# Attention on one core: the last values of a row behind the next row's first scores, raw transposes ahead of the last values

## The chip, the cores and the metric

The kernel runs on one core of a Trainium2 chip. The metric is the device time of one execution in microseconds (us). Four compute engines work side by side, each with its own list of instructions that it takes in order: TensorE (PE; its weight loads are shown apart as PEld), VectorE (DVE), ScalarE (ACT) and GpSimd (POOL). SyncE (SP) issues the DMA transfers. The engines wait for each other on semaphores only.

## The reference, cut to what matters

One decoder layer mixes differential attention and a linear recurrence. The change lies in the attention of the prompt (2048 tokens, 4 heads), which computes this:

```
s = einsum('bqhmd,bshmd->bhmqs', q, k) * A_DQK ** -0.5     # two score maps, m = 0, 1
s = where(k_pos <= q_pos, s, -inf)
p = softmax(s, axis=-1)
w = p[:, :, 0] - lam * p[:, :, 1]
o = einsum('bhqs,bshd->bqhd', w, v)
```

## The kernel before, in words

The program has three passes: projections and the recurrence, the attention of the prompt (`pass_attention`), then samples and output projection. Barriers part them, and only the second is touched.

The attention works in 64 **rows**. Row n is one head (n % 4) of one tile of 128 queries. The tiles come in the order `TILES`: 1, 3, 5, ... 15, then 14, 12, ... 0; tile i sees (i + 1) blocks of 128 keys. Rows 0 to 31 therefore grow (tile 15 has 16 blocks) and rows 32 to 63 shrink. A row is cut into chunks of up to 512 keys: one chunk in the tiles 0 to 3, four in the tiles 12 to 15.

The steps of a row, and the names used from here on:

- **raw transpose** (`prep`, L1348): 128 tokens of k or q as they come from memory are transposed into a bank of `p_sps`. ScalarE rounds them (L1241), VectorE subtracts what was rounded (L1281); the two together are the **split**. Each tile needs one to three new ones, taken one at a time at the start of a row of the tile before (`prepared(n)`).
- **scores** (`scores`, L1362): for one chunk, both maps, into two of the four `p_sps` banks. VectorE reads a bank (L1295, with mask and maximum) and so sets it free; the ring of four banks is shared with the raw transposes, in order of use.
- ScalarE takes the exponentials (L1247). Two rows later VectorE **combines** the two maps into weights (L1305, L1307, L1311).
- **weight transposes** (`weight_columns`, L1375), three rows behind the scores: one chunk of weights into `p_tps`; ScalarE evicts it to `p_WT` (L1256, two buffers).
- **values** (`values`, L1388): the evicted weights times V, added up in `p_ops`; VectorE scales a finished tile (L1320) and SP stores it.

The order on each engine is written out by hand in loops over n. TensorE's loop (L1395 to L1406) is, for each row n: its raw transposes; then for each chunk c the scores of (n, c), the weight transposes of (n - 3, c) and the values of (n - 3, c - 1); at the row's end the values of the last chunk of row n - 3. VectorE's loop is, for each n: combine row n - 2, split the raw rows of row n, read the scores of row n. SP loads a raw row when the one four places before it has been transposed, and between two tiles' loads it waits to store a finished tile.

Of the kernel before, what the change touches and what calls it, by code (L numbers as in the profile page):

```python
# [1094 lines left out]
def pass_attention(nc, io, keep, first, ahead):  # L1095


    with ExitStack() as ctx:
# [39 lines left out]
        n_heads = NP * H  # L1138
# [10 lines left out]
        def prepared(n):  # L1149
            u, h = divmod(n, H)  # L1150
            return tile_raw[u + 1][h - 1:h] if h and u + 1 < NP else ()
# [16 lines left out]
        def n_chunks(n):  # L1168
            return len(chunks[n // H]) if 0 <= n < n_heads else 0
# [167 lines left out]
        @block.tensor  # L1337
        def _(pe):
            def prep(r):
                k = raw_use[r]  # L1340
                if r < 3:
                    pe.wait_ge(s["raw"], 48)
                else:
                    pe.wait_ge(s["qk_load"][r % 4], 16 * (r // 4 + (r % 4 == 3)))
                if k >= 4:
                    pe.wait_ge(s["sps_read"], k - 3)
                for h in range(H):
                    mm = pe.transpose(sps[k % 4][:, h * P:(h + 1) * P], qk_in[r % 4][:, h * P:(h + 1) * P], ident[:, :])  # L1348
                mm.then_inc(s["sps_full"], 1)

            def scores(n, c):

                u, h = divmod(n, H)
                c0, w = chunks[u][c]
                if c == 0:
                    pe.wait_ge(s["sps_read"], raw_use[tile_raw[u][-1]] + 1)
                k = first_sc[n] + 2 * c
                pe.wait_ge(s["sps_read"], k - 2)
                for q, kk in ((Q_hi, K_hi), (Q_hi, K_lo), (Q_lo, K_hi)):
                    for m in range(2):  # L1360
                        d = slice(m * DQ, (m + 1) * DQ)
                        mm = pe.matmul(sps[(k + m) % 4][:, 0:w], q[u % 2][d, h, :], kk[d, h, c0:c0 + w],  # L1362
                                       start=(q is Q_hi and kk is K_hi), stop=(q is Q_lo))
                        if q is Q_lo:
                            mm.then_inc(s["sps_full"], 1)

            def weight_columns(n, c):
                g = first_wt[n] + c
                if c == 0:
                    pe.wait_ge(s["weights"], n + 1)  # L1370
                if g >= 2:
                    pe.wait_ge(s["wT"], g - 1)
                c0, w = chunks[n // H][c]
                for b in range(w // P):
                    mm = pe.transpose(tps[g % 2][:, b, :], sc[0][:, n % 4, c0 + b * P:c0 + (b + 1) * P], ident[:, :])  # L1375
                mm.then_inc(s["wT_ps"], 1)

            def values(n, c):
                u, h = divmod(n, H)
                g = first_wt[n] + c  # L1380
                c0, w = chunks[u][c]
                pe.wait_ge(s["wT"], g + 1)
                pe.wait_ge(s[f"v_load{c}"], 16)
                if h == 0 and c == 0 and u >= 2:
                    pe.wait_ge(s["out"], u - 1)
                for b in range(w // P):
                    kb = c0 // P + b
                    mm = pe.matmul(ops[u % 2][:, h, :], WT[:, g % 2, b, :], V[:, kb, h * DV:(h + 1) * DV],  # L1388
                                   start=(kb == 0), stop=(kb == TILES[u]))
                mm.then_inc(s["out_ps"], 1)  # L1390


            for r in tile_raw[0]:
                prep(r)
            for n in range(n_heads + 3):  # L1395
                n_s, n_v = n_chunks(n), n_chunks(n - 3)
                if n < n_heads:
                    for r in prepared(n):
                        prep(r)
                for c in range(max(n_s, n_v + 1)):  # L1400
                    if c < n_s:
                        scores(n, c)
                    if c < n_v:
                        weight_columns(n - 3, c)
                    if 1 <= c <= n_v:
                        values(n - 3, c - 1)  # L1406

# [820 lines left out]
```

## Time and profile before

| | us |
|---|---|
| median of three runs (lowest, highest) | 1562.51 (1561.43, 1567.98) |
| the profiled execution, by the same clock | 1564.51 |
| its span in the trace | 1562.7 |
| TensorE busy, of the span | 1492.3 |
| VectorE busy | 949.9 |
| ScalarE busy | 805.4 |
| GpSimd busy | 442.2 |
| mean granted clock of TensorE | 0.983 of full |

All figures but the first row come from one profiled execution; times in it count from the span's start. TensorE's busy time counts pipelined matmuls up to their modelled end, so neighbouring matmuls overlap, and a wait can be partly hidden in it: the distance from one start to the next says more. The attention pass lies between 885 and 1273 us of the span. In the timeline equal instructions that follow one another are merged into one line with a count. A group of values over b blocks shows as 2b matmuls, one of weight transposes as b, and scores as three lines of two.

### The profile page before, as it was taken

Reading aid. Unit: us, or ns where it says so; the run is one execution under the profiler, and the core shown is the slowest. Engines: PE = TensorE matmul, PEld = TensorE weight load, DVE = VectorE, ACT = ScalarE, POOL = GpSimd, SP = SyncE. Lnnn points to the kernel's source line nnn. Section 1 sums busy time; section 2 is a strip of 40 time slices with the busy share of each in tenths; the row PEclk is TensorE's granted clock in tenths of the full one; section 3 lists DMA queues with packets and bytes.
Section 4 is the critical chain, followed back from the end, with each engine's and each line's share of the span. In section 5 each row is a group of like instructions: output and inputs, shape, how many; then the busy total and the mean of one; then the engine's idle time right before and its main releaser. Section 6 shows DMA issues by size and latency. Waiting matters only on the chain. (4 is left out here: it accounts for less than half of the span.)

```text
span 1562.7 us, 29344 instructions
## 1 busy us (share of the span) xinstructions
PE 1492.3 (95%) x11140; PEld 1202.8 (77%) x11140; DVE 949.9 (61%) x2647; ACT 805.4 (52%) x1120; POOL 442.2 (28%) x572
## 2 busy tenths in 40 slices
PE   7999999999999999999999789999999968999998
PEld 5888888877788888888887567767777756777776
DVE  5322222216677777777777589888888866544432
ACT  5434333335666466566566566666666653433320
POOL 2333332223346546546645200000000012322210
PEclk9999999999999999999999799999999989999999
DMA  9544333436301111111110431100000228766652
GB/s 328 213 162 162 136 127 142 161 122 209 115 36 61 42 36 62 42 35 62 41 36 22 174 101 39 55 28 14 15 14 22 94 98 278 239 191 200 213 161 68
DMA packets 82829, 170.25 MB, mean 109 GB/s; under 512 B 9347, under 2 KB 20483, under 8 KB 82691
## 3 DMA queue, kind: packets, MB, share of 16 engines
q1 hardware_dynamic: 82690, 168.38, 31.6%
q8 instruction: 90, 1.47, 0.4%
q14 instruction: 49, 0.39, 0.1%
HBM read 112.25 MB, written 56.10 MB: 108 GB/s over the span
## 5 line engine op out<-in xcount | busy, mean ns | idle before, releaser
L92 PE MATMUL h_banks<-h_w_hi,h_x_hi 128*128 128x512 f32 x1024 | 408.4, 399 | 11.3 <-DVE h_x_lo L735 11.1
L93 PE MATMUL h_banks<-h_w_lo,h_x_hi 128*128 128x512 f32 x1024 | 400.1, 391 | 0.0
L94 PE MATMUL h_banks<-h_w_hi,h_x_lo 128*128 128x512 f32 x1024 | 400.0, 391 | 0.0
L92 PEld LDWEIGHTS h_banks<-h_w_hi,h_x_hi 128*128 128x128 f32 x1024 | 193.4, 189 | 49.3 <-DVE h_x_lo L735 11.1
L94 PEld LDWEIGHTS h_banks<-h_w_hi,h_x_lo 128*128 128x128 f32 x1024 | 192.9, 188 | 41.0
L93 PEld LDWEIGHTS h_banks<-h_w_lo,h_x_hi 128*128 128x128 f32 x1024 | 193.4, 189 | 37.0
L1295 DVE CUSTOM_DVE_ANT_0 p_scores<-p_sps,p_added 128x512 f32<-128x512 f32 (+3 forms) x320 | 178.4, 606 | 43.6 <-PE p_sps L1362 43.4
L154 POOL TENSOR_TENSOR h_stage_or_levels<-h_stage_or_levels,h_qk_or_hgrn 128x128 f32<-128x128 f32 x192 | 133.5, 695 | 235.5 <-ACT h_stage_or_levels L670 235.5
L1247 ACT ACTIVATE p_scores<-p_scores,p_nmx 128x256 f32<-128x256 f32 (+15 forms) x128 | 153.1, 1196 | 5.9 <-DVE p_nmx L1300 5.5
L1388 PE MATMUL p_ops<-p_V,p_WT 128*128 128x128 f32 x1088 | 146.4, 280 | 8.6 <-ACT p_WT L1256 8.4
L1388 PEld LDWEIGHTS p_ops<-p_V,p_WT 128*128 128x128 f32 x1088 | 132.6, 193 | 15.5 <-ACT p_WT L1256 14.1
L1256 ACT ACTIVATE p_WT<-p_tps 128x512 f32<-128x512 f32 (+3 forms) x160 | 84.7, 530 | 84.5 <-PE p_tps L1375 84.3
L2015 PE MATMUL f_yps<-f_w_hi,f_mT_hi 128*128 128x512 f32 x272 | 119.4, 439 | 4.9 <-DVE f_mT_lo L1815 3.3
L1705 POOL MEMSET f_Q<- 128x1024 f32 x1 | 1.0, 951 | 390.2 <-POOLq L58 390.2
L2016 PE MATMUL f_yps<-f_w_lo,f_mT_hi 128*128 128x512 f32 x272 | 109.0, 401 | 0.0
L2017 PE MATMUL f_yps<-f_w_hi,f_mT_lo 128*128 128x512 f32 x272 | 108.8, 400 | 0.0
L438 POOL TENSOR_TENSOR h_qk_or_hgrn<-h_qk_or_hgrn,h_qkg 128x1024 f32<-128x1024 f32 x17 | 41.6, 2449 | 229.5 <-DVE h_qk_or_hgrn L765 212.7
L155 POOL TENSOR_TENSOR h_stage_or_levels<-h_stage_or_levels,h_qk_or_hgrn 128x128 f32<-128x128 f32 x192 | 97.9, 510 | 0.0
L670 ACT ACTIVATE h_stage_or_levels<-h_stage_or_levels 128x2560 f32<-128x2560 f32 x32 | 75.2, 2349 | 42.4 <-DVE h_stage_or_levels L145 42.4
L1375 PE MATMUL p_tps<-ident,p_scores 128*128 128x128 f32 x544 | 93.8, 289 | 0.4 <-DVE p_scores L1311 0.4
L1375 PEld LDWEIGHTS p_tps<-ident,p_scores 128*128 128x128 f32 x544 | 57.3, 141 | 47.9 <-issue 31.1
L753 DVE TENSOR_REDUCE h_ss<-h_xs_sq_or_tok 128x8 f32<-128x512 f32 x34 | 22.8, 683 | 109.3 <-ACT h_xs_sq_or_tok L546 109.2
(232 smaller groups left out, 2591.7 us busy)
## 6 DMA issues: line engine op xcount, KB each, us to landing
h_stage_or_levels<-in_w_in SPq DMA_DIRECT2D x32, 512.0 KB, 6.2
h_xs_sq_or_tok<-in_xT SPq DMA_DIRECT2D x17, 512.0 KB, 5.7
h_qk_or_hgrn<-in_x SPq DMA_DIRECT2D x17, 512.0 KB, 5.9
tmp_xh_s<-h_x_hi SPq DMA_DIRECT2D x17, 512.0 KB, 3.0
h_x_hi<-tmp_xh_s SPq DMA_DIRECT2D x17, 512.0 KB, 3.7
tmp_xl_s<-h_x_lo SPq DMA_DIRECT2D x16, 512.0 KB, 4.2
h_x_lo<-tmp_xl_s SPq DMA_DIRECT2D x16, 512.0 KB, 4.6
f_xt<-in_x SPq DMA_DIRECT2D x16, 512.0 KB, 4.3
```

The costliest lines, as they stand in the source:

```text
L92: eng.matmul(out, x_hi[:, k, :], w_hi[:, k, :], start=(k == 0), stop=False)
L93: eng.matmul(out, x_hi[:, k, :], w_lo[:, k, :], start=False, stop=False)
L94: mm = eng.matmul(out, x_lo[:, k, :], w_hi[:, k, :], start=False, stop=(k == KD - 1))
L154: pool.tensor_tensor(e_up, e_up, q_up, ALU.mult)
L155: last = pool.tensor_tensor(e_lo, e_lo, k_lo, ALU.mult)
L1247: act.activation(row, row, ACT.Exp, bias=nmx[:, n % 2, m:m + 1], accum_out=ls[:, u % 2, m, h:h + 1]).then_inc(s["exp"], 1)
L1295: dve.tensor_tensor_reduce(sc[m][:, n % (4 - m), c0:c0 + w], sps[k % 4][:, 0:w], add, SCALE, -3e38, ALU.add, ALU.max, mx[:, n % 2, m, c:c ...
L1375: mm = pe.transpose(tps[g % 2][:, b, :], sc[0][:, n % 4, c0 + b * P:c0 + (b + 1) * P], ident[:, :])
L1388: mm = pe.matmul(ops[u % 2][:, h, :], WT[:, g % 2, b, :], V[:, kb, h * DV:(h + 1) * DV], start=(kb == 0), stop=(kb == TILES[u]))
L2015: pe.matmul(yps[g][:, :], hi[:, k, :], w_hi[:, k, cols], start=(k == KD // 2), stop=False)
L2016: pe.matmul(yps[g][:, :], hi[:, k, :], w_lo[:, k, cols], start=False, stop=False)
L2017: mm = pe.matmul(yps[g][:, :], lo[:, k, :], w_hi[:, k, cols], start=False, stop=(k == KD // 2 - 1))
```

## The change

Two things in TensorE's loop. The values of a chunk are kept back (`behind`) until after the scores and weight transposes that come next, also across the end of a row: the values of a row's last chunk now stand behind the first scores and the first weight transposes of the next row. (Where the row that supplies the values has fewer chunks than the row that supplies the scores, they still come within the row.) The raw transposes of row n + 1 move from the start of that row into the last chunk step of row n, behind its weight transposes and ahead of the values kept back. The orders of VectorE, ScalarE and SP are the same line for line.

```diff
             for r in tile_raw[0]:
                 prep(r)
+            behind = None
             for n in range(n_heads + 3):
                 n_s, n_v = n_chunks(n), n_chunks(n - 3)
-                if n < n_heads:
-                    for r in prepared(n):
-                        prep(r)
-                for c in range(max(n_s, n_v + 1)):
+                steps = max(n_s, n_v)
+                for c in range(steps):
                     if c < n_s:
                         scores(n, c)
                     if c < n_v:
                         weight_columns(n - 3, c)
-                    if 1 <= c <= n_v:
-                        values(n - 3, c - 1)
+                    if c == steps - 1 and n + 1 < n_heads:
+                        for r in prepared(n + 1):
+                            prep(r)
+                    if behind and c <= n_v:
+                        values(*behind)
+                        behind = None
+                    if c < n_v:
+                        behind = (n - 3, c)
+            values(*behind)
```

TensorE at the end of row 3, in row 4 and at the start of row 5, where tile 3 follows tile 1. Before (`p_tps` are weight transposes, `p_ops` values, `p_sps` from K scores, `p_sps` from ident a raw transpose):

```order
L1375 MATMUL p_tps<-ident,p_scores 128x128 x2
L1388 MATMUL p_ops<-p_V,p_WT 128x128 x2
L1362 MATMUL p_sps<-p_K_hi,p_Q_hi 128x512 x2
L1362 MATMUL p_sps<-p_K_lo,p_Q_hi 128x512 x2
L1362 MATMUL p_sps<-p_K_hi,p_Q_lo 128x512 x2
L1375 MATMUL p_tps<-ident,p_scores 128x128 x2
L1388 MATMUL p_ops<-p_V,p_WT 128x128 x2
L1348 MATMUL p_sps<-ident,raw_rows 128x128 x4
```

The same place in the changed program:

```order
L1375 MATMUL p_tps<-ident,p_scores 128x128 x2
L1362 MATMUL p_sps<-p_K_hi,p_Q_hi 128x512 x2
L1362 MATMUL p_sps<-p_K_lo,p_Q_hi 128x512 x2
L1362 MATMUL p_sps<-p_K_hi,p_Q_lo 128x512 x2
L1375 MATMUL p_tps<-ident,p_scores 128x128 x2
L1348 MATMUL p_sps<-ident,raw_rows 128x128 x4
L1388 MATMUL p_ops<-p_V,p_WT 128x128 x2
```

The scores of row 4 now follow row 0's weight transposes at once; row 0's values come behind them, behind the next weight transposes and behind the raw transpose of row 5.

TensorE at the end of row 28 and the start of row 29 (four chunks, the last with two blocks of weights). Before:

```order
L1375 MATMUL p_tps<-ident,p_scores 128x128 x2
L1388 MATMUL p_ops<-p_V,p_WT 128x128 x6
L1348 MATMUL p_sps<-ident,raw_rows 128x128 x4
L1362 MATMUL p_sps<-p_K_hi,p_Q_hi 128x512 x2
L1362 MATMUL p_sps<-p_K_lo,p_Q_hi 128x512 x2
L1362 MATMUL p_sps<-p_K_hi,p_Q_lo 128x512 x2
L1375 MATMUL p_tps<-ident,p_scores 128x128 x4
L1362 MATMUL p_sps<-p_K_hi,p_Q_hi 128x512 x2
```

The same place in the changed program:

```order
L1375 MATMUL p_tps<-ident,p_scores 128x128 x2
L1348 MATMUL p_sps<-ident,raw_rows 128x128 x4
L1388 MATMUL p_ops<-p_V,p_WT 128x128 x4
L1362 MATMUL p_sps<-p_K_hi,p_Q_hi 128x512 x2
L1362 MATMUL p_sps<-p_K_lo,p_Q_hi 128x512 x2
L1362 MATMUL p_sps<-p_K_hi,p_Q_lo 128x512 x2
L1375 MATMUL p_tps<-ident,p_scores 128x128 x4
L1388 MATMUL p_ops<-p_V,p_WT 128x128 x2
L1362 MATMUL p_sps<-p_K_hi,p_Q_hi 128x512 x2
```

The raw transpose passes both groups of values; the four blocks of the third chunk stay ahead of row 29's first scores, and the two blocks of the last chunk move between row 29's first and second scores.

TensorE in row 58 (tile 2, one chunk; the values are row 55's, of four blocks and one) and at the start of row 59. Before:

```order
L1362 MATMUL p_sps<-p_K_hi,p_Q_hi 128x384 x2
L1362 MATMUL p_sps<-p_K_lo,p_Q_hi 128x384 x2
L1362 MATMUL p_sps<-p_K_hi,p_Q_lo 128x384 x2
L1375 MATMUL p_tps<-ident,p_scores 128x128 x5
L1388 MATMUL p_ops<-p_V,p_WT 128x128 x5
L1362 MATMUL p_sps<-p_K_hi,p_Q_hi 128x384 x2
```

The same place in the changed program:

```order
L1362 MATMUL p_sps<-p_K_hi,p_Q_hi 128x384 x2
L1362 MATMUL p_sps<-p_K_lo,p_Q_hi 128x384 x2
L1362 MATMUL p_sps<-p_K_hi,p_Q_lo 128x384 x2
L1375 MATMUL p_tps<-ident,p_scores 128x128 x4
L1388 MATMUL p_ops<-p_V,p_WT 128x128
L1375 MATMUL p_tps<-ident,p_scores 128x128
L1388 MATMUL p_ops<-p_V,p_WT 128x128 x4
L1362 MATMUL p_sps<-p_K_hi,p_Q_hi 128x384 x2
```

Row 54's last block of values now comes within row 58, and row 55's last block goes behind row 59's first scores.

## Rows read from the trace of the kernel before

**Rows 1.** Busy time by stage: stretch, its length, engines (instructions), granted clock, DMA share, GB/s.

```profile
885.00:908.00 23.00, 18.51 (x83) 13.11 (x84) 14.25 (x48) 12.12 (x31) 0.53 (x1) 0.54 0.52 184
908.00:1043.00 135.00, 124.19 (x940) 93.14 (x939) 120.93 (x351) 89.21 (x155) 0.00 (x0) 1.00 0.17 56
1043.00:1246.00 203.00, 200.85 (x1553) 156.48 (x1552) 171.46 (x487) 134.91 (x213) 0.00 (x0) 1.00 0.10 35
1246.00:1273.00 27.00, 20.93 (x151) 15.61 (x149) 19.95 (x80) 15.50 (x52) 0.00 (x0) 0.97 0.08 30
```

**Rows 2.** Waits of TensorE, 885 to 1275: waited for, us in total, times, longest.

```profile
PE p_ops L1388 <- ACT p_WT L1256: 8.4, 17, 0.7
...
PE p_sps L1362 <- DVE p_Q_lo L1281: 6.2, 8, 1.4
PE p_sps L1362 <- DVE p_K_lo L1281: 5.8, 9, 1.2
PE p_sps L1348 <- DMA raw_rows<-out_k_p: 1.0, 2, 0.8
```

**Rows 3.** Timeline of row 26: start, us, engine, line, operation [idle before, releaser].

```profile
1024.44 0.50 PE L1362 MATMUL p_sps<-p_K_hi,p_Q_hi 64*128 64x512 f32 x2
...
1026.40 0.68 DVE L1281 TENSOR_TENSOR p_K_lo<-p_sps,p_K_hi 128x512 fp32r<-128x512 f32 x1
...
1027.14 0.50 PE L1362 MATMUL p_sps<-p_K_hi,p_Q_hi 64*128 64x512 f32 x2 [1.16 <-DVE p_K_lo L1281]
```

**Rows 4.** Timeline of TensorE in row 28.

```profile
1044.57 0.66 PE L1375 MATMUL p_tps<-ident,p_scores 128*128 128x128 f32 x4
1045.15 0.50 PE L1362 MATMUL p_sps<-p_K_hi,p_Q_hi 64*128 64x512 f32 x2
...
1046.05 0.66 PE L1375 MATMUL p_tps<-ident,p_scores 128*128 128x128 f32 x4
1046.54 1.06 PE L1388 MATMUL p_ops<-p_V,p_WT 128*128 128x128 f32 x8
1047.63 0.50 PE L1362 MATMUL p_sps<-p_K_hi,p_Q_hi 64*128 64x512 f32 x2
```

**Rows 5.** Timeline of rows 3 and 4, TensorE and VectorE.

```profile
898.17 0.68 DVE L1281 TENSOR_TENSOR p_Q_lo<-p_sps,p_Q_hi 128x512 fp32r<-128x512 f32 x1
...
899.06 1.22 PE L1388 MATMUL p_ops<-p_V,p_WT 128*128 128x128 f32 x4 [0.47 <-ACT p_WT L1256]
...
900.21 0.79 PE L1362 MATMUL p_sps<-p_K_hi,p_Q_hi 64*128 64x512 f32 x2
...
902.03 0.69 DVE L1295 CUSTOM_DVE_ANT_0 p_scores<-p_sps,p_added 128x512 f32<-128x512 f32 x1 [1.41 <-PE p_sps L1362]
...
902.95 1.22 PE L1388 MATMUL p_ops<-p_V,p_WT 128*128 128x128 f32 x4 [0.47 <-ACT p_WT L1256]
```

**Rows 6.** Busy time late in the ramp, columns as in rows 1.

```profile
902.95:906.30 3.35, 3.35 (x14) 2.50 (x14) 1.98 (x7) 1.67 (x5) 0.00 (x0) 0.50 0.01 2
```

**Rows 7.** Timeline of row 10, TensorE and VectorE.

```profile
922.35 0.66 PE L1348 MATMUL p_sps<-ident,raw_rows 128*128 128x128 f32 x4 [0.18 <-DMA raw_rows<-out_k_p]
...
924.45 0.68 DVE L1295 CUSTOM_DVE_ANT_0 p_scores<-p_sps,p_added 128x512 f32<-128x512 f32 x1
```

**Rows 8.** Timeline of TensorE in row 61 and the start of row 62.

```profile
1262.89 0.55 PE L1375 MATMUL p_tps<-ident,p_scores 128*128 128x128 f32 x3
...
1264.02 0.94 PE L1388 MATMUL p_ops<-p_V,p_WT 128*128 128x128 f32 x6 [0.58 <-ACT p_WT L1256]
...
1264.88 0.33 PE L1362 MATMUL p_sps<-p_K_hi,p_Q_hi 64*128 64x128 f32 x2
```

**Rows 9.** Waits of VectorE, 1245 to 1269, columns as in rows 2.

```profile
DVE p_scores L1295 <- PE p_sps L1362: 1.9, 4, 0.6
DVE p_rl L1305 <- ACT p_scores L1247: 1.8, 5, 0.5
DVE p_Q_lo L1281 <- ACT p_Q_hi L1241: 0.4, 1, 0.4
```

**Rows 10.** Timeline of TensorE, end of row 54 and start of row 55.

```profile
1241.00 2.01 PE L1388 MATMUL p_ops<-p_V,p_WT 128*128 128x128 f32 x14
1242.94 0.51 PE L1362 MATMUL p_sps<-p_K_hi,p_Q_hi 64*128 64x512 f32 x2
```

## The prediction

> **What bounds the kernel now.** I read the busy table by stage first. The attention pass, the only code that changes, takes some 388 us of the span and falls into four stages [rows 1]. In the ramp (rows 0 to 6, up to 908) TensorE runs at half clock and is busy 18.5 of 23 us. From 908 to 1043 VectorE is busy 121 of 135 us and TensorE 124. From 1043 to 1246 TensorE is busy 201 of 203. In the tail (rows 56 to 66) nothing is full: 21 us TensorE and 20 VectorE in 27.
>
> Next the list of TensorE's waits over the whole pass [rows 2]. It has three kinds that matter here: values waiting for the evicted weights, 8.4 us in 17 places; scores waiting for VectorE's split of a raw row, 6.2 and 5.8 us; raw transposes waiting for DMA, 1.0 us. The change can only bring the first kind, and whatever is queued behind it, forward. So the question for each stage is whether something that sets the end stands behind a waiting group of values.
>
> **The change part by part.** No instruction is added or removed, and VectorE, ScalarE and SP keep their orders. TensorE's order changes in two ways: a row's last values go behind the next row's first scores and weight transposes, and a raw transpose goes one group of values ahead of where it stood, into the row before.
>
> *VectorE's stage, 908 to 1043: nothing.* In row 26 the first scores start at 1024.44, the split runs 1026.40 to 1027.08, and the second scores start at 1027.14, after an idle 1.16 [rows 3]. That idle time is not the values' fault. Between the last scores of one row and the second scores of the next, TensorE has the same groups in both orders (weight transposes, two groups of values, one raw transpose, first scores, weight transposes), only sorted differently. What they wait for, the split, stands behind VectorE's combination of weights, which starts when the last scores have been read. This ring of last scores, reading, combination, split, second scores holds nothing that is moved, so its period stays. The raw transpose comes earlier, so ScalarE's half of the split does too, but VectorE does not wait for that half here. So the 12.0 us of waits for splits [rows 2] stay, and I count zero.
>
> *TensorE's stage, 1043 to 1246: nothing but its last rows.* A full engine gains only where a transition gets cheaper. Four weight transposes ahead of scores take 0.58 (1044.57 to 1045.15), ahead of values 0.49 (1046.05 to 1046.54) [rows 4]: entering scores costs 0.09. Both orders enter scores equally often, once a chunk; in the new one it is from values. Values into scores shows up only with its sum (four blocks, 1.09 in rows 4, at a chunk's full width), so the bounds are zero and 0.09 for each of the 28 rows from 28 to 55, 2.5 us. I take zero, because the count of entries is the same.
>
> *The ramp.* Row 4's scores are ready to go when the split of 898.17 ends at 898.85. They start at 900.21, because row 0's values stand ahead, and these wait 0.47 for ScalarE until 899.06 [rows 5]. In the new order the scores start at about 898.9, 1.3 earlier, and VectorE, which waits 1.41 for them until 902.03, gets them that much sooner. The next values wait 0.47 again at 902.95 [rows 5]; they too are out of the way of row 5's scores, so these come 1.3 + 0.5 = 1.8 earlier. I count 1.5 of it as VectorE's lead when it turns full, since its next split also waits for a raw transpose and for ScalarE. The clock is the second half. In 902.95:906.30 TensorE was busy throughout at half clock [rows 6], and the stage after ran at 1.00 [rows 1]: the rise came after its first stretch without a gap, which began at 902.95. In the new order that stretch begins at 898.9, with the scores of row 4, since nothing then waits. If the rise moves with it, row 5's scores take 0.90 (1045.15 to 1046.05, rows 4) and not some 1.5, and the transposes around them halve too: another 0.9. I take both, 2.4 us, with 1.0 (no earlier rise, and a third of the lead lost) and 3.3 (the 0.9 once more, if it rises earlier yet) as the ends.
>
> *One loss in the ramp's wake.* The raw transpose of row 10 starts at 922.35 after waiting 0.18 for its DMA [rows 7]. That transfer is ordered behind the store of the first tile, so it moves with VectorE, not with TensorE. In the new order the transpose would like to start a group of four blocks sooner, cannot, and the values and row 10's first scores queue behind it. The scores then start after transpose and values, some 1.0 later than now, against VectorE reading at 924.45 [rows 7], which had about 0.5 to spare. Loss 0.5, between 0 and 1.0. The Trainium skill, page "TensorE: Matmul & The Clock Gate", section "Step-by-step: what each phase is for", states that matmuls stay in program order and only weight loads are pulled ahead of them; no run here shows an exception, and by that rule a waiting raw transpose holds back values that are long ready, and the 0.5 stands; could values pass it, the sum below would be 0.5 higher. It is the rule that speaks most against this change.
>
> *The tail.* In row 61 the three weight transposes start at 1262.89, the values 1264.02 after idling 0.58 for ScalarE, and the next scores only at 1264.88 [rows 8]. In the new order these scores do not stand behind that wait. What is late next? VectorE: from 1245 to 1269 it waits 1.9 us for scores, 1.8 for ScalarE's exponentials (ScalarE itself waits for weight transposes behind those scores) and 0.4 for a split [rows 9]. Its own work there leaves no room for more, so 4.1 us is what the rows 56 to 63 can give. TensorE without its wait needs 1.4 from weight transposes to the next scores (1264.88 less 1262.89 less 0.58), and in the stage as a whole TensorE (20.9 with the waits' overlap) and ScalarE (15.5) have no more work than VectorE's 20.0 and its least gaps [rows 1], so I take all 4.1; the bounds are half of it and all.
>
> *The change of limit at row 55.* Rows 48 to 54 are TensorE's, and the last group of values waits a little in each: the 14 values at 1241.00 take 1.94 until the next scores [rows 10], against 1.09 for four blocks [rows 4] and 0.86 for three [rows 8] at the most, so about 0.2 a row by the shortest spacings, 1.2 in six rows. And where VectorE takes over as the limit, it now gets row 55's scores before three blocks of values, not behind: 0.86 at most, of which I keep 0.3, because the second scores of that row don't move by it. Together 1.5, between 0.5 and 2.1.
>
> **Sum.** 2.4 less 0.5, plus 4.1, plus 1.5: 7.5 us. The profiled execution took 1564.5 (span 1562.7), so 1557.0 on its scale; the median of the runs shown is 1562.5, 2.0 lower, so I forecast 1555.0. About 0.5%, or 7.8 us, is what a measurement of this kernel tells from no change: the forecast lies on that line.
>
> **The rivals.**
> *A: the waits change their name.* The tail's VectorE finds another thing late, for instance the exponentials, which are in ScalarE's order behind the same evictions, and gives only half of its 4.1; the clock rises where it did. Then 2.0 + 1.0 + 1.0 = 4.0 us, 1558.5. For it: 1.8 of the 4.1 are waits for ScalarE. Against: ScalarE's own idle time there is for weight transposes, which come sooner.
> *B: the full stage yields too.* If values into scores costs nothing extra, 2.5 us more, and the upper ends of ramp and row 55 with it: 7.5 + 2.5 + 1.5 = 11.5, 1551. For it: only TensorE's sum is seen, not that transition. Against: the count of entries. Here the Trainium skill, page "Perfetto Trace Analysis", section "Identifying the Most-Contended Engine", says that matmul busy time is no good measure and weight-load time is; by that measure the stage has 156.5 of 203 us [rows 1], and there would be room for this rival.
> *C: slower, raw transposes in front.* Each moved raw transpose stands ahead of ready values and of the next scores. If the rows of q and k land after TensorE asks for them not once but in all 18 rows from row 5 on that bring one in the growing tiles, at about 1 us each (the group of values it overtook), and VectorE starves each time, 18 us are lost against 7.5 won: 1573. It decides from the point where the DMA lands less than one group of values ahead of the transpose. Against: only two such waits now, 1.0 us [rows 2], and the stores that hold the loads back finish a tile earlier.
> *D: nothing moves.* Everything VectorE gets earlier it gives back at the next split: 1561.5. Against: no split stands in rows 58 to 63.
>
> **How the numbers follow.** Forecast 0.5, A 0.25, B 0.14, C 0.07, D 0.04. The forecast's own range is 1552.5 to 1558; a little under half of it lies under 1554.7. Faster: 0.5 x 0.45 + 0.14 + 0.03 from the near edge of A, 0.40. Slower: 0.07. Within 0.5%: 0.53. The range of 8 in 10 takes in B and A with their spread, and leaves out C and the far ends: 1550 to 1560.5.
>
> **What would show it right or wrong.** In the new profile, values waiting for evicted weights go from 8.4 us to under 2, all at the very end. The waits for splits stay at 11 to 13 us: if they fall, my zero for the VectorE stage is wrong. Row 4's scores start within 0.2 us of the end of the split before them, and the granted clock reaches 1.00 some 3 us earlier after the pass begins. One raw transpose, row 10's, waits over 1 us for its DMA. VectorE's waits in the tail fall from 4.1 to under 1. The stretch from row 28 to row 47 keeps its length within 1 us. A tail that shortens by under 3 us, or a stage before 1043 that lengthens, would make the forecast wrong.

## The result and the profile after

The changed kernel takes 1554.06 us (median of 7 runs, 1551.63 to 1555.69), the kernel before 1562.51 (7 runs, 1560.86 to 1567.98). The ratio is 0.9935, with a 95% interval of 0.9916 to 0.9953: 0.65% faster, or 0.54% by the two medians. Forecast was 1555.0, between 1550.0 and 1560.5.

The execution profiled after the change took 1551.63 us, the fastest of the seven; its span is 1549.9. From its first raw transpose to its last values the attention pass takes 378.2 us (884.20 to 1262.39), against 387.3 before (885.55 to 1272.88): 9.1 us less. I use this length below, since the rest of the program differs by 3.5 us between two profiles of the changed kernel.

Busy time by stage, after, columns as in rows 1; the borders are those of rows 1, moved to where the same rows begin and end:

```profile
884.20:903.70 19.50, 16.58 (x84) 12.36 (x84) 13.93 (x47) 11.85 (x30) 0.53 (x1) 0.56 0.58 207
903.70:1039.00 135.30, 122.90 (x938) 93.79 (x938) 121.10 (x348) 92.34 (x156) 0.00 (x0) 1.00 0.17 55
1039.00:1239.80 200.80, 198.87 (x1553) 157.48 (x1553) 171.29 (x488) 136.18 (x214) 0.00 (x0) 1.00 0.11 35
1239.80:1263.00 23.20, 19.26 (x152) 15.35 (x151) 19.82 (x80) 15.38 (x51) 0.00 (x0) 1.00 0.09 35
```

The two full stages are about as full as in [rows 1]. The ramp is some 3 us shorter (counted from the first raw transpose both times), the third stage 2 and the tail some 4. TensorE's waits in the pass, after:

```profile
PE p_sps L1362 <- DVE p_Q_lo L1281: 7.2, 10, 1.4
...
PE p_sps L1362 <- DVE p_K_lo L1281: 5.6, 9, 1.2
PE p_tps L1375 <- DVE p_scores L1311: 2.5, 4, 1.6
PE p_sps L1348 <- DMA raw_rows<-out_k_p: 1.9, 2, 1.1
PE p_sps L1362 <- DVE p_mx L1295: 1.3, 3, 0.8
PE p_sps L1348 <- DVE p_mx L1295: 1.0, 1, 1.0
PE p_ops L1388 <- ACT p_WT L1256: 0.7, 2, 0.4
```

Beside [rows 2] the first kind is gone: values wait 0.7 us in 2 places, not 8.4 in 17. Waits for splits are as long as they were (12.8 against 12.0). Weight transposes wait longer for VectorE's combination (0.4 before) and scores longer for a bank (0.3 before); a raw transpose that waits for a bank is new.

Where the time went is read best on VectorE, which each row passes once: L1300 closes the reading of a row. Four of its 64 instructions before, for rows 5, 28, 55 and 63:

```profile
908.06 0.15 DVE L1300 TENSOR_REDUCE p_nmx<-p_mx 128x2 f32<-128x2 f32 x1
...
1052.35 0.16 DVE L1300 TENSOR_REDUCE p_nmx<-p_mx 128x2 f32<-128x8 f32 x1
...
1245.86 0.16 DVE L1300 TENSOR_REDUCE p_nmx<-p_mx 128x2 f32<-128x4 f32 x1
...
1268.63 0.15 DVE L1300 TENSOR_REDUCE p_nmx<-p_mx 128x2 f32<-128x2 f32 x1
```

and after:

```profile
904.01 0.16 DVE L1300 TENSOR_REDUCE p_nmx<-p_mx 128x2 f32<-128x2 f32 x1
...
1048.59 0.16 DVE L1300 TENSOR_REDUCE p_nmx<-p_mx 128x2 f32<-128x8 f32 x1
...
1239.77 0.16 DVE L1300 TENSOR_REDUCE p_nmx<-p_mx 128x2 f32<-128x4 f32 x1
...
1258.65 0.15 DVE L1300 TENSOR_REDUCE p_nmx<-p_mx 128x2 f32<-128x2 f32 x1
```

Row 5 closes 908.06 - 885.55 = 22.51 us behind the pass's first raw transpose before, and 904.01 - 884.20 = 19.81 behind it after: a **lead** of 2.70. The table holds this lead for the kernels of this study, each against the profile of before, and the pass's gain at its last values. Each ratio is against runs of before on the same chip in the same round; their medians lie between 1561.52 and 1563.65.

| kernel | time, us | ratio to before, 95% interval | row 5 | 10 | 28 | 47 | 55 | 63 | end |
|---|---|---|---|---|---|---|---|---|---|
| the change | 1554.06 | 0.9935 [0.9916, 0.9953] | 2.7 | 2.3 | 2.4 | 2.6 | 4.7 | 8.6 | 9.1 |
| change_again | 1555.43 | 0.9955 [0.9937, 0.9972] | 2.6 | 2.2 | 2.3 | 2.4 | 4.6 | 8.4 | 8.5 |
| values_only | 1553.18 | 0.9935 [0.9914, 0.9957] | 2.5 | 2.5 | 2.6 | 2.8 | 5.0 | 8.5 | 9.0 |
| raw_only | 1560.44 | 0.9972 [0.9956, 0.9988] | 1.1 | 0.8 | 0.8 | 0.8 | 1.6 | 2.0 | 2.0 |
| late_rows | 1555.48 | 0.9944 [0.9923, 0.9965] | -0.1 | -0.1 | -0.1 | -0.1 | 2.1 | 5.9 | 6.0 |
| early_rows | 1561.45 | 0.9980 [0.9967, 0.9993] | 2.0 | 2.0 | 2.0 | 2.0 | 2.0 | 2.0 | 2.0 |
| first_group | 1562.72 | 0.9993 [0.9982, 1.0004] | 1.3 | 1.3 | 1.3 | 1.3 | 1.3 | 1.3 | 1.2 |
| split_first | 1547.25 | 0.9887 [0.9869, 0.9905] | 2.1 | 0.6 | 8.0 | 9.8 | 12.1 | 15.9 | 16.1 |
| values_split_first | 1557.89 | 0.9959 [0.9946, 0.9972] | 1.6 | 0.5 | 1.3 | -0.5 | 1.2 | 4.7 | 5.2 |
| before_split_first | 1574.13 | 1.0058 [1.0043, 1.0073] | -1.6 | -5.3 | -6.4 | -11.3 | -11.4 | -11.4 | -11.9 |
| split_from_12 | 1544.14 | 0.9886 [0.9870, 0.9903] | 2.7 | 2.3 | 9.8 | 11.6 | 13.8 | 17.7 | 18.0 |
| split_from_16 | 1544.77 | 0.9888 [0.9872, 0.9905] | 2.0 | 0.9 | 7.7 | 9.5 | 11.8 | 15.7 | 16.2 |

The first line is the result: 2.7 us from the ramp, 0.4 given back at row 10, 0.3 from there to row 47, 2.1 in rows 48 to 55, 3.9 in rows 56 to 63, and 0.5 behind them.

### The profile page after: what moved, and what is told of

It reads as the page before. It is cut to its first block and busy times, and to the rows that moved or that the text cites. A ratio compares the mean times of both kernels' runs of the same rounds, so it can differ in the third digit from the quotient of the medians.

```text
span 1549.9 us, 29344 instructions
## 1 busy us (share of the span) xinstructions
PE 1482.2 (96%) x11140; PEld 1201.2 (78%) x11140; DVE 948.3 (61%) x2647; ACT 809.1 (52%) x1120; POOL 442.1 (29%) x572
## 5 line engine op out<-in xcount | busy, mean ns | idle before, releaser
L92 PE MATMUL h_banks<-h_w_hi,h_x_hi 128*128 128x512 f32 x1024 | 408.1, 399 | 11.6 <-DVE h_x_lo L735 11.1
L1295 DVE CUSTOM_DVE_ANT_0 p_scores<-p_sps,p_added 128x512 f32<-128x512 f32 (+3 forms) x320 | 178.8, 607 | 40.1 <-PE p_sps L1362 39.5
```

Of the source, the lines that this page charges most:

```text
L92: eng.matmul(out, x_hi[:, k, :], w_hi[:, k, :], start=(k == 0), stop=False)
L1295: dve.tensor_tensor_reduce(sc[m][:, n % (4 - m), c0:c0 + w], sps[k % 4][:, 0:w], add, SCALE, -3e38, ALU.add, ALU.max, mx[:, n % 2, m, c:c ...
```

## The experiments

### Each half of the change by itself

**values_only** keeps the values back, but puts the raw transposes at the start of their row again (against the changed kernel):

```diff
             for n in range(n_heads + 3):
...
+                if n < n_heads:
+                    for r in prepared(n):
+                        prep(r)
...
-                    if c == steps - 1 and n + 1 < n_heads:
-                        for r in prepared(n + 1):
-                            prep(r)
```

> Only the first half of the change: a row's last values go behind the next row's first scores; the raw transposes stand at the start of their row as before. From its first raw transpose to its last values the attention pass took 387.3 us before and 378.2 after the change. Theory (waiting values held back scores): there are no raw transposes behind row 29, so everything that is won from row 48 on (5.9 us after the change) stays; in the ramp row 4's scores start within 0.2 us of the split before them, and the losses of rows 8 to 10, where after the change a raw transpose waits 1.0 for a bank and 1.1 for its DMA, go: pass 376 to 379, time 1552 to 1555. Rival (the raw transposes in front make the ramp's gain, since ScalarE's half of the split starts earlier): lead at row 8 under 1 us, pass 380 to 382, time 1556 to 1558.

Measured: 1553.18 us, pass 378.4, no different from the change. The expectation has an error: there are raw transposes behind row 29, one per tile for its q rows. Its number for the late rows holds all the same. The waits of raw transposes in rows 9 and 10 cost less than I took: without them the lead stays at 2.5 from row 5 to row 12, with them it falls from 2.7 to 2.3. **raw_only** has the raw transposes in the row before, and the values in their row:

```diff
                     if c < n_v:
                         behind = (n - 3, c)
+                if behind:
+                    values(*behind)
+                    behind = None
```

> Only the second half of the change: raw transposes in the row before, ahead of its last values; the values stay in their row. Theory (waiting values held back scores): from row 48 on no gain (within 0.5 us of before), row 4's scores behind row 0's values as before, lead at row 8 under 1 us, and the raw transposes of rows 9 and 10 still in front: pass 386.5 to 388.5, time 1561 to 1564. Rival (raw transposes make the ramp's gain): lead at row 12 of 2 to 3 us, pass 384 to 385.5, time 1559 to 1560.5.

Measured: 1560.44 us, pass 385.4. That is the rival's range for the pass, but not for its reason: the lead at row 12 is 0.8, as the theory has it, and 1.2 us came from row 48 on, where the theory has none (the same error). In rows 47 to 57 of before VectorE waits for ScalarE's half of the q split (1.3 us in 3 places), and ScalarE for the raw transpose; either half of the change removes VectorE's wait. In the ramp too the halves overlap: in raw_only row 0's values still stand ahead of row 4's scores and wait 0.47, yet the clock rose 18.7 us behind the first raw transpose, not 20.8, in time for row 5's scores. So their gains, 2.0 and 9.0, do not add up to 9.1.

### Early and late rows apart

**late_rows** and **early_rows** do the whole change from the boundary of rows 47 and 48 on, or up to that of rows 7 and 8; elsewhere the order of before stands:

```diff
+                early, carry = n >= 47, n >= 47     # early_rows: n < 8, n < 8
+                if not n - 1 >= 47 and n < n_heads:
+                    for r in prepared(n):
+                        prep(r)
...
-                    if c == steps - 1 and n + 1 < n_heads:
+                    if early and c == steps - 1 and n + 1 < n_heads:
...
+                if behind and not carry:
+                    values(*behind)
+                    behind = None
```

> The whole change, but only from the boundary of rows 47 and 48 on; the rows before stand as before. Theory (change of limit at row 55 and tail, by themselves): rows 0 to 47 as before within 0.5 us, rows 48 to 66 shorter by 5.5 to 6.3 us, pass 381 to 382, time 1556 to 1557. Rival (the tail's gain hangs on what the earlier rows have brought forward, such as evictions and buffers): under 3 us, pass over 384, time over 1559.

Measured: pass 381.3, 6.0 us less, all of it from row 48 on; 1555.48 us. The theory holds.

> The whole change, but only up to the boundary of rows 7 and 8; all later rows as before. Theory (the ramp's lead is carried through the full stages): clock up 2 to 3.5 us earlier, lead at row 8 of 3 to 4 us, at row 28 of 2.5 to 4, because the raw transposes of rows 9 and 10 are not moved and give nothing back; from row 48 on no gain; pass 383.3 to 384.8, time 1558.5 to 1560. Rival (VectorE's full stage takes the lead back, as its splits still come when they did): lead under 1 us at row 28, pass 386.5 to 387.5, time 1561.5 to 1562.5.

Measured: pass 385.3, 2.0 us less, and the lead is the same 2.0 from row 5 to the end: no stage takes it back. The theory holds in kind; its range ended 0.5 us short of this pass and 1.5 short of the time (1561.45), because I read the lead at row 8 off TensorE (3.4 there), which only stood further ahead of VectorE. With 6.0 from the late rows that makes 8.0 of the 9.1.

The rest of the ramp is the clock. Both kernels have the same order up to row 7, but in the profile of early_rows TensorE came up to full clock 18.8 us behind the first raw transpose, and after the change 17.3. The stretch at half clock in which the pass begins, from the clock's fall to its rise, in the profiles of before, of early_rows, after the change, and of split_from_16 (used below), columns as in rows 1:

```profile
882.44:906.33 23.89, 17.31 (x76) 12.29 (x76) 13.04 (x45) 11.73 (x29) 0.53 (x1) 0.50 0.57 201
883.02:903.50 20.48, 15.87 (x72) 11.56 (x72) 12.89 (x44) 11.06 (x28) 0.53 (x1) 0.50 0.63 223
880.99:901.47 20.48, 14.35 (x66) 10.75 (x66) 12.15 (x44) 11.11 (x28) 0.54 (x2) 0.50 0.66 234
883.76:907.65 23.89, 16.66 (x75) 12.24 (x76) 14.62 (x49) 11.73 (x29) 1.60 (x2) 0.50 0.56 201
```

In early_rows and after the change it is equally long. What differs is where the pass begins in it: 1.7 us behind the fall (884.69) in the one, 3.2 (884.20) in the other. Row 5's scores then run at half clock in the one and at full clock in the other, and the lead at row 5 is 2.02 against 2.70: 1.5 us of clock for 0.7 us of lead, with no difference in the order up to there.

**first_group** has `n < 4` in place of `n < 8`: one group of values goes behind row 4's scores.

> The whole change, but only up to the boundary of rows 3 and 4: one group of values (row 0's) goes behind row 4's scores, the raw transposes of rows 1 to 4 stand in the row before; all later rows as before. It parts the ramp's two terms, the lead (1.5) and the clock's earlier rise (0.9). Theory (the rise comes after TensorE's first stretch without gaps): the values of row 1 wait again ahead of row 5's scores, the clock rises 1 us or more later than in the run of the early rows, and the lead at row 12 is 0.5 to 1.3 of that run's 2.0. Rival (the rise does not hang on those gaps): the clock rises when it did there (17.3 us after the first raw transpose), lead at row 12 of 1.5 to 2.

Measured: lead 1.33 from row 5 on, two thirds of that of early_rows, and a rise of the clock at 19.3 us: 0.5 later than in early_rows, not 1 or more. The lead comes out where the theory had its upper end, the rise fits neither (the 17.3 in the rival is that of the change; early_rows had 18.8). But the run does not test the tie to TensorE's gaps, since the gap that it was to bring back is not there. Row 0's values stand right ahead of row 1's and cover ScalarE's time, one line of eight matmuls with no idle time:

```profile
901.23 1.91 PE L1388 MATMUL p_ops<-p_V,p_WT 128*128 128x128 f32 x8
```

Counted from the clock's fall the rise comes 20.5 us later here as well. What sets it stays open (below).

### VectorE's ring

**split_first** is the changed kernel with VectorE's splits ahead of its combination; **values_split_first** and **before_split_first** do the same to values_only and to the kernel before:

```diff
-                if 2 <= n < n_heads + 2:
-                    combine(n - 2)
                 if n < n_heads:
                     for r in prepared(n):
                         split_lo(r)
+                if 2 <= n < n_heads + 2:
+                    combine(n - 2)
+                if n < n_heads:
                     rows(n)
```

> The changed kernel, and on VectorE the splits of row n go ahead of the combination of row n - 2 (before and after the change they stand behind it). It tests the ring by which the prediction set VectorE's stage to zero: last scores, reading, combination, split, second scores. Theory (the ring bounds that stage): with the combination out of the ring the second scores are ready while VectorE combines; TensorE's waits for splits, 12.8 us after the change, fall under 4, VectorE's 11.6 us of waits for scores in the stage of rows 8 to 27 mostly go, and that stage is 6 to 10 us shorter (TensorE is busy 123 of its 135 us); nothing else moves; time 1544 to 1548. Rival (VectorE then waits for ScalarE's half of the split instead, which stands behind evictions and exponentials): waits for L1241 of 6 us or more on VectorE, gain under 3 us, time 1551 to 1554. Rival (TensorE is the limit there anyway): no gain, its waits turn into waits for banks.

Measured: 1547.25 us, pass 371.2, 7.0 us less than the change. TensorE's waits of split_first:

```profile
PE p_sps L1349 <- DVE p_mx L1295: 2.9, 4, 1.6
PE p_sps L1363 <- DVE p_mx L1295: 2.9, 5, 1.2
...
PE p_sps L1363 <- DVE p_Q_lo L1281: 1.4, 1, 1.4
```

The waits for splits go from 12.8 us to 1.4, and the lead grows by 7.4 from row 10 to 28, where the change had 0.1. The ring was what bounded that stage. The first rival's waits came too (VectorE waits 9.0 us for ScalarE's half beside the pass's first split), but its waits for scores fell by 14.3, from 39.5 to 25.2. In rows 28 to 47 it gives 1.8 more, at the splits of the q rows.

> As the run of values alone (raw transposes at the start of their row), and on VectorE the splits ahead of the combination. It tells whether the raw transposes ahead, worth 0.2 us in the pass so far, matter once the split is early. Theory (ScalarE's half then decides): the raw transpose now stands behind the next row's turn on TensorE, VectorE waits for ScalarE's half 0.5 to 1 us in each of the 20 rows that bring a raw row in the growing tiles, so a third to two thirds of what the split ahead gives with raw transposes in front; time 1547 to 1551. Rival (raw transposes ahead matter nowhere): equal to the run with both within 1 us.

Measured: 1557.89 us, pass 382.2, 3.8 longer than in values_only. The theory has the cause right and its consequence far too small: nothing is left of the gain. VectorE's waits of this kernel, 906 to 1039:

```profile
DVE p_K_lo L1281 <- ACT p_K_hi L1241: 6.4, 7, 1.2
DVE p_Q_lo L1281 <- ACT p_Q_hi L1241: 2.7, 3, 1.2
DVE p_scores L1295 <- PE p_sps L1363: 2.0, 3, 0.7
```

> The kernel before, and on VectorE the splits ahead of the combination: that move by itself, without the change. Theory (ring): the stage of rows 8 to 27 gives 2 to 7 us, less than with the change since the raw transpose stands behind the last values; ramp, rows 48 to 55 and tail as before; time 1556 to 1561. Rival (the split ahead holds the combination back, and nothing is won): 1562 to 1566.

Measured: 1574.13 us, 0.58% slower than before and outside both ranges. I expected a gain and was wrong. VectorE's waits, 885 to 1270:

```profile
DVE p_scores L1295 <- PE p_sps L1363: 23.7, 30, 1.4
DVE p_Q_lo L1281 <- ACT p_Q_hi L1241: 20.7, 13, 2.4
DVE p_K_lo L1281 <- ACT p_K_hi L1241: 19.1, 13, 4.9
```

4.9 of the last line is the pass's first split, which waits in every kernel. The other 34.9 us in 25 places are the wait for ScalarE's half, up to 2.4 us each, because the raw transpose still stands behind the last values; and now the combination is queued behind it. Of the 11.9 us 5.3 are gone by row 10, where the clock has a part as well: it rose 27.7 us behind the first raw transpose, 6.9 later than before. The raw transposes ahead, worth nothing in the change as it stands, are thus worth 11 us of the pass once the split is early (371.2 against 382.2).

**split_from_12** and **split_from_16** put the split ahead only from that row on, with the change:

```diff
+                if 12 <= n < n_heads:
+                    for r in prepared(n):
+                        split_lo(r)
                 if 2 <= n < n_heads + 2:
                     combine(n - 2)
                 if n < n_heads:
-                    for r in prepared(n):
-                        split_lo(r)
+                    if n < 12:
+                        for r in prepared(n):
+                            split_lo(r)
                     rows(n)
```

> The changed kernel with VectorE's split ahead of its combination from row 12 on only; in rows 0 to 11 it stays behind, as in the change. With the split ahead from the start TensorE's lead over before fell from 2.2 (the change) to 0.5 us at row 11, since VectorE waited for ScalarE's half 2.0 us in five places; from row 16 on it gained. Theory (in the short rows VectorE comes to the split before ScalarE's half is there): rows 0 to 11 as in the change, pass 368.5 to 370 against 371.2 with the split ahead everywhere; time 1544.5 to 1546.5. Rival (the 1.7 us is given back later, since TensorE is the limit from row 28 on and takes up the slack): pass 371 to 371.5, time as with the split ahead everywhere.

> As the one before, but the split goes ahead from row 16 on. Theory: rows 12 to 15 gained nothing on the change with the split ahead (1.28 behind it at row 12, 1.33 at row 15), so the start from row 16 is equal within 0.5 us to the start from row 12. Rival (each row with the split ahead gives its share of the ring's 7 us): 1 to 1.5 us more than the start from row 12.

Measured: 1544.14 and 1544.77 us. The first is as the theory says: the lead at row 10 is that of the change, the pass 369.3, 18.0 us under before; it is the fastest kernel here, 0.7% under the change (1555.43 on the same chip). Of the 1.9 us by which its pass is shorter than split_first's, though, 0.6 are there at row 5 and go with the clock, which rose 1.4 us later in split_first. The second's profile has the clock's rise at 19.6 us, and so 0.7 less lead already at row 5; at row 10, where its raw transpose waits 1.67 for the DMA and not 1.14, it loses 0.5 more. So its pass of 371.2 can't be held against the first. From row 12 to row 28 the first's lead grows by 7.5, the second's by 6.8: the earlier start is worth some 0.65, between the theory's 0.5 and the rival's 1 to 1.5, and none of it comes in rows 12 to 15. The times are equal.

> The changed kernel once more, beside the two above and on the same chip: 1552 to 1556, pass 377.5 to 379. If the rise of the clock after the first raw transposes falls elsewhere than 17.3 us behind the first of them, the lead at row 6 changes by some two fifths of that shift (0.68 for 1.5 us between the change and the run of the early rows).

Measured: 1555.43 us, pass 378.9. The rise is at 17.6 us, the lead at row 5 2.56 against 2.70: 0.14 for 0.3 us, as expected.

## Why the prediction was right

The time came out 0.9 us under the forecast, with the sum's mechanism: terms of 7.5 us, of which the profile shows 9.1 in the pass and the medians 8.5 in all. Step by step, from the first line of the table:

*VectorE's stage, zero: right.* The lead moves by 0.1 from row 10 to row 28, the waits for splits are 12.8 us (11 to 13 were named), and split_first shows the ring by taking its combination out.

*TensorE's stage, zero of 0 to 2.5: right*, 0.2 from row 28 to row 47. The prediction lacked the price of values into scores, which the trace of before had: in this stage eight matmuls of values take 0.99 until scores and 0.89 until weight transposes, at the least. The two traces together show the same. The end of row 29 before:

```profile
1061.58 1.50 PE L1388 MATMUL p_ops<-p_V,p_WT 128*128 128x128 f32 x12
1063.01 0.50 PE L1362 MATMUL p_sps<-p_K_hi,p_Q_hi 64*128 64x512 f32 x2
```

and after:

```profile
1057.82 1.06 PE L1388 MATMUL p_ops<-p_V,p_WT 128*128 128x128 f32 x8
1058.80 0.50 PE L1362 MATMUL p_sps<-p_K_hi,p_Q_hi 64*128 64x512 f32 x2
```

Six blocks in one piece take 1.43 until the next scores. In two pieces they take 0.98 for four, as shown, and 0.54 for two (the least of the four such groups in rows 28 to 47 after), 1.52. So scores entered from values cost 0.09 more, as much as from weight transposes [rows 4], and the two cancel. Rival B needed the first to be nothing. The weight-load measure cited for it, from the Trainium skill's page "Perfetto Trace Analysis", section "Identifying the Most-Contended Engine", would have left room in this stage: its weight loads fill 157.48 of 200.80 us after the change. The trace does not bear that out for this reordering, which found 0.2. It does not show a stage without room either, since split_first took 1.8 from the same rows.

*The ramp, 2.4: 2.7.* TensorE after the change, row 4 and the start of row 5:

```profile
897.64 0.79 PE L1362 MATMUL p_sps<-p_K_hi,p_Q_hi 64*128 64x512 f32 x2 [0.41 <-DVE p_Q_lo L1281]
...
899.22 0.69 PE L1375 MATMUL p_tps<-ident,p_scores 128*128 128x128 f32 x2
899.70 1.06 PE L1348 MATMUL p_sps<-ident,raw_rows 128*128 128x128 f32 x4
900.55 1.05 PE L1388 MATMUL p_ops<-p_V,p_WT 128*128 128x128 f32 x4
901.54 0.50 PE L1362 MATMUL p_sps<-p_K_hi,p_Q_hi 64*128 64x512 f32 x2
```

The split ahead ends at 897.50 and the scores start 0.14 behind it, and from there TensorE has no gap until row 5's scores run at full clock (0.50, not the 0.79 that scores took at half clock [rows 5]). The lead of the order is 2.0 (early_rows; 1.3 of it from the first group), where I took 1.5: the rise falls 1.5 us behind the start of row 5's scores in early_rows and 1.4 in before, so the clock has next to no part in it. The earlier clock is worth 0.7, where I took 0.9.

The size of that second part is right and its reason is not shown. I had tied the rise to TensorE's first stretch without a gap. The rise came 3.5 us earlier, as said, but the tie does not hold across the runs: that stretch begins 13.4 us behind the first raw transpose both after the change and in split_from_16, whose order is the same there, and the rise comes 3.8 us later in the one and 6.2 in the other. Where the rise falls against row 5 varies between profiles of one order, so the 0.7 is in part luck.

*The raw transposes, -0.5: -0.4.* TensorE after, rows 8 to 10:

```profile
913.26 0.63 PE L1348 MATMUL p_sps<-ident,raw_rows 128*128 128x128 f32 x4 [0.99 <-DVE p_mx L1295]
...
918.18 0.66 PE L1348 MATMUL p_sps<-ident,raw_rows 128*128 128x128 f32 x4 [1.12 <-DMA raw_rows<-out_k_p]
918.67 1.06 PE L1388 MATMUL p_ops<-p_V,p_WT 128*128 128x128 f32 x8
919.65 0.50 PE L1362 MATMUL p_sps<-p_K_hi,p_Q_hi 64*128 64x512 f32 x2
```

Row 10's waits 1.12 for its DMA, the values and the scores start behind it, and VectorE's lead falls from 2.68 to 2.30; in values_only it doesn't. The size is not fixed: in split_from_16, with the same order up to there, the wait is 1.67 and the lead falls by 0.9. By the rule that matmuls stay in program order (the Trainium skill, page "TensorE: Matmul & The Clock Gate", section "Step-by-step: what each phase is for") that had to be so, and the trace agrees. The wait of row 9's transpose for a bank I had not seen; it costs VectorE nothing. Rival C's mechanism is there, at this one place of 18.

*The change of limit, 1.5 of 0.5 to 2.1: 2.1.* Two parts were too small. In tile 4 TensorE after the change, rows 54 and 55:

```profile
1233.89 0.83 PE L1388 MATMUL p_ops<-p_V,p_WT 128*128 128x128 f32 x6
1234.65 0.33 PE L1362 MATMUL p_sps<-p_K_hi,p_Q_hi 64*128 64x128 f32 x2
...
1235.51 1.06 PE L1388 MATMUL p_ops<-p_V,p_WT 128*128 128x128 f32 x8
1236.50 0.50 PE L1362 MATMUL p_sps<-p_K_hi,p_Q_hi 64*128 64x512 f32 x2
```

The values take 0.76 and 0.99, 1.75 against the 1.94 of [rows 10], which hid a wait, and the step from weight transposes to them takes 0.09 less than the one to scores did; a row takes 4.01 (1232.49 to 1236.50) against 4.30, so 0.3 and not 0.2. And VectorE's waits for the q split, 0.9 us in rows 48 to 55, went, of which the prediction had nothing. Row 53, where most of that wait stood, gives 0.9 of the 2.1; raw_only, with the values in their row, has 0.6 there. Rows 48 and 52 give nothing.

*The tail, 4.1: 3.9.* VectorE from the end of row 55 to the end of row 63, after, columns as in rows 2:

```profile
DVE p_scores L1295 <- PE p_sps L1362: 0.6, 2, 0.4
DVE p_rl L1305 <- ACT p_scores L1247: 0.4, 1, 0.4
```

Waits of 4.1 us [rows 9] fell to 1.0, not quite under 1. The wait that came up in its place is TensorE's own, in row 61:

```profile
1252.78 0.33 PE L1362 MATMUL p_sps<-p_K_hi,p_Q_hi 64*128 64x128 f32 x2
...
1253.82 0.55 PE L1375 MATMUL p_tps<-ident,p_scores 128*128 128x128 f32 x3 [0.49 <-DVE p_scores L1311]
...
1254.96 0.33 PE L1362 MATMUL p_sps<-p_K_hi,p_Q_hi 64*128 64x128 f32 x2
```

Where values waited 0.58 for ScalarE [rows 8], the weight transposes now wait 0.49 for VectorE's combination: VectorE sets the pace, and a row takes 2.18 instead of 2.47. Rival A was this change of name, and it took a quarter of the waits, not half. The 0.8 us between 3.1 of waits and 3.9 are at the end of this document.

*The 0.5 behind row 63* was in no term: before, the clock fell 1.3 us ahead of the pass's last values; after the change it fell behind them. That is luck and not the change: in change_again it fell 2.85 us ahead of them, and the gain at the end is the lead of row 63 (8.5 and 8.4).

## What to carry to other kernels

Read what a reordering gives on the engine that is the limit: TensorE's starts ran 4 us ahead at row 8 where VectorE, and with it the end, had 2.7. A ring of waits between two engines is not opened by reordering work that does not stand in it; take a member out (here the combination, 7 us), and see first that what then comes next is ready, or the same move costs 12 us. Two edits of which one looks worthless and the other harmful can be worth much together (with the values kept back, the raw transposes ahead gave 0.2 us of the pass, the split ahead cost 3.8, and both gave 7.2), so a 2 by 2 of runs is cheap.

## What the hardware showed unexpectedly

The clock's rise at the start of the pass falls between 17.3 and 27.7 us behind its first raw transpose (17.3 after, 17.6 change_again, 18.8 early_rows, 19.3 first_group, 20.8 before, 21.1 late_rows, 27.7 before_split_first), also between kernels with the same order up to there. Counted from the clock's fall, which lies 1.2 to 4.3 us ahead of that transpose, most of the difference is gone: the stretch at half clock is 20.5 us long in the changed kernel, both times, and in the seven others that have one half of the change or both in rows 0 to 3, and 23.9 in before and late_rows. Only split_from_16, with 23.9, breaks this, so the order does not settle it; the longest, 30.7, is that of before_split_first. What sets the length stays open. An earlier rise gave 0.3 to 0.4 us of lead at row 5 for each us (0.68 for 1.54, 0.14 for 0.34, 0.69 for 2.34 between split_from_12 and split_from_16).

A wait on VectorE costs more than its length. From row 55's end to row 63's its instructions are the same and their lengths add up to the same 19.9 us, but its busy time falls from 17.66 to 16.92 us as its waits go from 10 to 3: an instruction that need not wait starts, in most places, some 0.07 to 0.09 before the one ahead has ended (1239.77 with 0.16, the next at 1239.84), and one behind a wait does not.
